# Splitting each weight chunk ahead of a slot's other work, and dropping zero fills under narrowed matmuls

**Profiler page.** How to read it: one execution, slowest core, us unless ns; L and a number is a source line. 1 busy time by engine, 2 the same in 40 slices (tenths; PEclk the granted TensorE clock), 3 DMA queues, 4 the chain that set the end, 5 groups by cost and what they waited for, 6 DMA issues and landing times.

```text
span 2139.1 us, 38050 instructions
## 1 busy us (share of the span) xinstructions
PE 2116.7 (99%) x16496; PEld 1981.5 (93%) x16496; DVE 1469.5 (69%) x1850; ACT 1039.8 (49%) x1418; POOL 29.1 (1%) x53
## 2 busy tenths in 40 slices
PE   7999999999999999999999999999999999999998
PEld 7999999988999999998888999999999999988886
DVE  7766556767767698796665677898666665555665
ACT  6554334444555555453434554665444444454454
POOL 0100000110000000000000000000000000000000
PEclk9999999999999999999999999999999999999999
DMA  9765665675448879796566656866676775555552
GB/s 322 246 218 190 190 214 179 224 241 176 144 158 279 290 237 298 260 317 223 186 208 206 217 174 208 269 226 227 228 260 222 257 235 188 197 190 194 178 207 108
DMA packets 339604, 470.05 MB, mean 220 GB/s; under 512 B 14861, under 2 KB 312621, under 8 KB 326702
## 3 DMA queue, kind: packets, MB, share of 16 engines
q1 hardware_dynamic: 338286, 466.93, 65.1%
q0 software_dynamic: 1152, 0.70, 0.2%
HBM read 464.80 MB, written 2.10 MB: 218 GB/s over the span
## 4 chain that ended last, share of the span: by engine, by line
PE 98%; DVE 1%; ACT 1%; issue 0%; DMA 0%; SPq 0%; ACTq 0%; DVEq 0%
PE ps L2010 71%; PE ps L2021 11%; PE ps L2029 4%; PE ps L2041 1%; PE ps L2099 1%; PE ps L2361 1%; PE ps L2263 1%; PE ps L2301 1%; PE ps L2295 1%; PE ps L1965 1%; PE ps L2159 0%; PE ps L2180 0%; PE ps L2372 0%; PE ps L2384 0%; PE ps L2385 0%; PE ps L2324 0%
## 5 line engine op out<-in xcount | busy, mean ns | idle before, releaser
L1224 DVE TENSOR_TENSOR wlo<-raw,whi 128x1024 fp32r<-128x1024 f32 (+1 forms) x668 | 813.0, 1220 | 461.4 <-ACT whi L619 455.6
L619 ACT ACTIVATE whi<-raw 128x1024 fp32r<-128x1024 f32 (+1 forms) x668 | 705.1, 1056 | 641.8 <-PE ps L2010 476.4
L2010 PE MATMUL ps<-f_hi,whi 128*128 128x256 f32 x2112 | 422.0, 281 | 0.0
L2010 PE MATMUL ps<-f_lo,whi 128*128 128x256 f32 x2112 | 412.9, 277 | 0.0
L2010 PE MATMUL ps<-f_hi,wlo 128*128 128x256 f32 x2112 | 412.7, 277 | 0.0
L2010 PEld LDWEIGHTS ps<-f_hi,whi 128*128 128x128 f32 x2112 | 320.3, 188 | 11.5 <-issue 9.2
L2010 PEld LDWEIGHTS ps<-f_lo,whi 128*128 128x128 f32 x2112 | 319.1, 188 | 0.0
L2010 PEld LDWEIGHTS ps<-f_hi,wlo 128*128 128x128 f32 x2112 | 319.1, 188 | 0.0
L2010 PE MATMUL ps<-phi,whi 128*128 128x256 f32 (+2 forms) x1440 | 301.3, 290 | 0.5 <-DVE wlo L1224 0.4
L2010 PE MATMUL ps<-plo,whi 128*128 128x256 f32 (+2 forms) x1440 | 288.5, 282 | 0.0
L2010 PE MATMUL ps<-phi,wlo 128*128 128x256 f32 (+2 forms) x1440 | 288.2, 281 | 0.0
(11 more groups left out here) (386 smaller groups left out, 2617.6 us busy)
## 6 DMA issues: line engine op xcount, KB each, us to landing
raw<-w_in_dram SPq DMA_DIRECT2D x151, 1024.0 KB, 7.3
raw<-ada_w_dram SPq DMA_DIRECT2D x96, 1024.0 KB, 4.9
raw<-ffn_w_up_dram SPq DMA_DIRECT2D x88, 1024.0 KB, 5.1
raw<-ffn_w_down_dram SPq DMA_DIRECT2D x44, 1024.0 KB, 5.1
raw<-w_out_dram SPq DMA_DIRECT2D x32, 1024.0 KB, 7.4
raw<-w_branch_dram SPq DMA_DIRECT2D x16, 1024.0 KB, 8.0
arena<-xT_dram SPq DMA_DIRECT2D x4, 544.0 KB, 7.2
arena<-ctxT_dram SPq DMA_DIRECT2D x4, 512.0 KB, 8.1
```

The costliest lines, as they stand in the source:

```text
L619: nc.scalar.activation(whi[slot_of(c)][:, 0:w], src, ACT.Copy).then_inc(S("split_hi"), 1)
L1224: v.tensor_tensor(wlo[slot_of(c)][:, 0:w], src, whi[slot_of(c)][:, 0:w].bitcast(F32), ALU.subtract).then_inc(S("split_lo"), 1)
L2010: l = mm(ps[2 * p + h][0:m, b:b + tt.stop - tt.start], wx[:, k], x[:, xi, tt], start=first, stop=last)
```

**Starting point.**

| | before |
|---|---|
| time, median of 3 runs (lowest to highest) | 2137.37 us (2137.14 to 2141.16) |
| time of the profiled execution | 2141.16 us |
| span of the profiled execution | 2139.1 us |
| TensorE matmul / weight load busy | 2116.7 us (99%) / 1981.5 us (93%) |
| VectorE busy | 1469.5 us (69%) |
| ScalarE busy | 1039.8 us (49%) |
| GpSimd busy | 29.1 us (1%) |
| DMA | 470.05 MB, 220 GB/s mean |
| granted TensorE clock, mean | 0.997 |

**Computes.**

```python
def hybrid_layer(x, ...):                 # first block
    h = rms_norm(x, norm_g)
    proj = h @ w_in                        # q_a k_a v_a z_a q_i k_i w_i q_b f_b i_b z_b gates
    ...
    o_a = dsa_attention(q, k, v, qi, ki, wi, chunk_ids, topk)
    y_a = o_a.reshape(B, T, BRANCH_WIDTH) * jax.nn.silu(z_a)
    ...
    o_b = hgrn2_chunkwise(qb, 1.0 - f, vb, jnp.log(f)).astype(x.dtype)
    ...
    p = jnp.einsum('btnc,ncd->btnd', y, w_branch)
    g = jax.nn.sigmoid(gates.reshape(B, T, N_BRANCH, D))
    return x + jnp.sum(g * p, axis=2) @ w_out

def second_block(x, c, ctx, ...):
    mod = (s_lat @ ada_w[l] + ada_b[l])[:, None, :]
    ...
    h = modulate(rmsnorm(x, norm1_g[l]), sh1, sc1)
    q, k, v, f, hy = split_projection(h @ w_in[l])
    a = neighbourhood_attention(heads(q), heads(k), heads(v), kc_h, vc_h, na_rpb[l])
    y = merge_groups(a, fourier_mix(f), hyena_mix(hy, ...), mix_norm_g[l])
    x = x + g1 * (y @ w_out[l])
    x = x + g2 * conv_gated_mlp(modulate(rmsnorm(x, norm2_g[l]), sh2, sc2), *ffn)
    return rmsnorm(x, final_norm_g)
```

**Modification.** The split of chunk c+4 moves from the end of the slot to its beginning on ScalarE and on VectorE: ahead of the read-out of a finished unit, and ahead of all side work. The zero fills of KDT, v_b, v_a, PT, hid and w3 and the waits for them go, and the matmuls that read those operands contract over the 16 or 64 rows that hold data. One further wait goes, that of the odd early units of the gated MLP for `cv_all`.

```diff
--- before.py
+++ after.py
@@ -555,15 +555,10 @@
 
             nc.gpsimd.memset(ones32[:, :], 1.0).then_inc(S("cst_zero"), 1)
 
-            nc.gpsimd.memset(KDT[:, :, 0:128], 0.0).then_inc(S("cst_zero"), 1)
-
             pool.wait_ge(S("pl_lo"), 16)
             nc.gpsimd.memset(attn, 0.0).then_inc(S("hg_zero"), 1)
             nc.gpsimd.memset(Qt, 0.0).then_inc(S("hg_zero"), 1)
             nc.gpsimd.memset(Kt, 0.0).then_inc(S("hg_zero"), 1)
-            pool.wait_ge(S("mm"), START["QB"])
-            nc.gpsimd.memset(v_b[:, 0, :], 0.0).then_inc(S("cst_zero"), 1)
-            nc.gpsimd.memset(v_a[:, 0, :], 0.0).then_inc(S("cst_zero"), 1)
 
 
             pool.wait_ge(S("hg_mean"), 4)
@@ -580,13 +575,6 @@
                 for o, n in pairs:
                     nc.gpsimd.dma_start(partner[o:o + n, c % 2, 0:w], chunk[o + n:o + 2 * n, :]).then_inc(S(f"nk_rot{c % 2}"), 16)
                     nc.gpsimd.dma_start(partner[o + n:o + 2 * n, c % 2, 0:w], chunk[o:o + n, :]).then_inc(S(f"nk_rot{c % 2}"), 16)
-            pool.wait_ge(S("x_mean"), 2)
-            nc.gpsimd.memset(PT[:, :, 0:128], 0.0).then_inc(S("hg_zero"), 1)
-            pool.wait_ge(S("mm"), START["F"])
-            nc.gpsimd.memset(hid[64:128, :], 0.0).then_inc(S("hg_zero"), 1)
-            pool.wait_ge(S("pl_lo"), 32)
-            pool.wait_ge(S("ada_sum"), 1)
-            nc.gpsimd.memset(w3[64:128, :], 0.0).then_inc(S("hg_zero"), 1)
 
 
         @block.scalar
@@ -798,8 +786,6 @@
             def tokens_of(n):
 
                 dst, k = (v_b, n) if n < 8 else (v_a, n - 8)
-                if n == 0:
-                    act.wait_ge(S("cst_zero"), 6)
                 act.wait_ge(S("vt_tp"), n + 1)
                 nc.scalar.activation(dst[0:META, 0, 128 * k:128 * k + 128], ps[6][0:META, 0:128], ACT.Copy)
                 nc.scalar.activation(dst[:, 1:3, 128 * k:128 * k + 128], rx(ps[6][:, 128:384], 2), ACT.Copy).then_inc(S("vt_tok"), 1)
@@ -810,6 +796,8 @@
                 name, _, i = UNITS[u]
                 if q == 0 and u + 1 < len(UNITS) and UNITS[u + 1][1] == "DN":
                     down_hi(u + 1)
+                if c + 4 < CHUNKS:
+                    hi(c + 4)
                 if c + 1 == C0[u + 1]:
                     if name == "L":
                         glu_mid(u)
@@ -855,8 +843,6 @@
                 h = s - S_KDT
                 if 0 <= h < 8:
                     act.wait_ge(S("kd_tp"), h + 1)
-                    if h == 0:
-                        act.wait_ge(S("cst_zero"), 4)
                     if h >= 2:
                         act.wait_ge(S("kd_mm"), h - 1)
                     nc.scalar.activation(KDT[0:META, h % 2, 0:128], ps[4 + h % 2][0:META, 0:128], ACT.Copy)
@@ -913,8 +899,6 @@
                 b = s - S_AT - 4
                 if 0 <= b < 16:
                     act.wait_ge(S("at_tp"), b + 1)
-                    if b == 0:
-                        act.wait_ge(S("hg_zero"), 5)
                     if b >= 2:
                         act.wait_ge(S("at_pv"), b - 1)
                     nc.scalar.activation(PT[0:META, b % 2, 0:128], ps[6][0:META, 0:128], ACT.Copy)
@@ -983,8 +967,6 @@
                     nc.scalar.activation(wi[:, :, :], rx(ps[6][:, 0:32], 2), ACT.Copy, scale=16 ** -0.5 * 64 ** -0.5).then_inc(S("wi_set"), 1)
                 recurrence(c)
                 attention(c)
-                if c + 4 < CHUNKS:
-                    hi(c + 4)
 
             wait_evacs(act, U0["GB"] + 7)
             def context(s):
@@ -1381,8 +1359,6 @@
                     dve.wait_ge(S("mm"), C0[u])
                     if i:
                         dve.wait_ge(S("gate_sum"), i)
-                    if i % 2 == 1:
-                        dve.wait_ge(S("cv_all"), 12 + i + 1)
                     for h in range(2):
                         v.tensor_copy(shw[:, h:h + 1], ps[2 * p + h][:, 256:257])
                     for h in range(2):
@@ -1437,6 +1413,8 @@
                 name, _, i = UNITS[u]
                 if q == 0 and u + 1 < len(UNITS) and UNITS[u + 1][1] == "DN":
                     down_lo(u + 1)
+                if c + 4 < CHUNKS:
+                    lo(c + 4)
                 if c + 1 == C0[u + 1]:
                     if name == "FB":
                         forget(u, i)
@@ -1681,8 +1659,6 @@
                 first_planes(c)
                 recurrence(c)
                 attention(c)
-                if c + 4 < CHUNKS:
-                    lo(c + 4)
                 ada_half(c)
 
             def context(s):
@@ -2113,7 +2085,7 @@
                     pe.wait_ge(S("kd_t"), h + 1)
                     pe.wait_ge(S("vt_tok"), 8)
                     vb = slice(128 * h, 128 * h + 128)
-                    mm(ps[4 + h % 2][:, 256:384], KDT[:, h % 2, 0:128], v_b[:, 0, vb], start=True, stop=True)
+                    mm(ps[4 + h % 2][:, 256:384], KDT[0:META, h % 2, 0:128], v_b[0:META, 0, vb], start=True, stop=True)
                     mm(ps[4 + h % 2][:, 384:512], KDT[:, h % 2, 128:256], v_b[:, 1, vb], start=True, stop=True).then_inc(S("kd_mm"), 1)
                 g = s - S_OUT
                 if 0 <= g < 4:
@@ -2169,7 +2141,7 @@
                         pe.wait_ge(S("att_out"), b - 1)
                     g = slice(128 * (h // 2), 128 * (h // 2) + 128)
                     o = ps[4 + (b + 1) % 2][:, 272:400]
-                    mm(o, v_a[:, 0, g], PT[:, b % 2, 0:128], start=True, stop=False)
+                    mm(o, v_a[0:META, 0, g], PT[0:META, b % 2, 0:128], start=True, stop=False)
                     mm(o, v_a[:, 1, g], PT[:, b % 2, 128:256], start=False, stop=False)
                     mm(o, v_a[:, 2, g], PT[:, b % 2, 256:384], start=False, stop=True).then_inc(S("at_pv"), 1)
                 if 0 <= a < 16:
@@ -2245,14 +2217,13 @@
                         if s == S_FIL + 9 * o + 2 * t:
                             pe.wait_ge(S("sin"), 2)
                             pe.wait_ge(S("fil_in"), 80)
-                            pe.wait_ge(S("hg_zero"), 7)
                             if t == 1:
                                 pe.wait_ge(S("fil"), 2 * o + 1)
                             elif o == 1:
                                 pe.wait_ge(S("nyq"), 1)
                             for d in range(2):
                                 c = 512 * (2 * o + d)
-                                l = mm(ps[4 + d][:, :], hid[:, 128 * t:128 * t + 128], w3[:, c:c + 512], start=True, stop=True)
+                                l = mm(ps[4 + d][:, :], hid[0:64, 128 * t:128 * t + 128], w3[0:64, c:c + 512], start=True, stop=True)
                             l.then_inc(S("fil_mm"), 1)
                     m = s - S_FIL - 9 * o - 4
                     if 0 <= m < 4:
```

**Estimate beforehand.** TensorE was taken to bound the kernel, with 2116.7 of 2139.1 us matmul time. Terms of -0.4 us for weights, +0.5 for late operands and 0 for memsets gave 2137.5 us, range 2130 to 2148 us.

**Outcome.** New time over old: 1.006, so slower.

| | before | after |
|---|---|---|
| median | 2137.37 us | 2151.63 us |
| lowest to highest of 5 runs | 2137.07 to 2141.16 us | 2149.98 to 2152.38 us |
| profiled execution: time, span | 2141.16, 2139.1 us | 2151.62, 2149.7 us |

The ratio is 1.006, with a 95% interval of 1.0046 to 1.0074: the change made the kernel slower, by 10 to 16 us. The two profiled spans differ by 10.6 us.

The account below looks back on a forecast made before the run.

Parts of the forecast that it names:

- the narrower contractions keep their columns, so I count nothing for them: Matmuls on TensorE cut to the rows holding data: claimed to cost or gain nothing, as their column counts stay.
- waiting for weights: TensorE's waits for the split weights sum to 12.7 us; splitting earlier was claimed to gain only 0.4 us.
- the low plane of the merged branches: First chunks of the first output projection: tightest late operand found, claimed to cost perhaps 0.5 us.
- The slack of 3.8 us forecast for the exponential in the neighbourhood stage: Exponential moves from 1268.70 to about 1270.9; TensorE transposes its result at 1275.6, so 3.8 us of slack stay.
- The zero fills: Memsets dropped from GpSimd's 29.1 us of work: claimed to change the time by 0, as GpSimd is hardly waited for.
- The strongest way to a slower kernel: Late operands stop TensorE by 0.3 us in some 50 slots, 15 us, to 2152 us; slower by over 0.2%: 0.20.

**Why the prediction was wrong.**

The kernel was forecast at 2137.5 us, within 2130 to 2148 us, and took 2151.63 us, against 2137.37 us before. The main cause is the narrowing of contractions to 16 and 64 rows: at 28 places of the trace the weight loads fall back by 0.39 us each, or a little less, 10.58 us of the 10.65 us between the two profiled spans. With that half of the change alone the kernel took 2151.2 us, and with the other half alone, the new order of the splits, 2140.24 us, beside 2138.88 us for the kernel before on the same chip.

**The step that failed: "the narrower contractions keep their columns, so I count nothing for them".** The time of a matmul by itself is indeed the same: two 16-row loads that follow one another are 0.108 us apart, no more than those of 128 rows. What the step left out is the neighbours. TensorE normally loads the next weights while the present matmul streams: in these traces a load mostly starts 0.003 us after the start of the matmul ahead of it. When the row count goes from 128 to 16 or 64, or back, the load starts later: 0.209 us after the start of a 256-column matmul, 0.198 us after a narrowed 128-column one, 0.517 us after a 512-column one. Taking off the time for which each streams (0.118, 0.108 and 0.428 us, the usual steps of such loads), 0.09 us is left in all three. So at a change of row count the next load waits until the stream is over and 0.09 us longer. The narrowed parts stand singly among products of 128 rows (16 of the probabilities by the values, 8 of the decayed keys by the values, and 4 slots with two filter products each), so nearly every one of the 28 places pays twice, 0.386 us in all at most of them and 10.58 us in sum. The forecast priced the matmul and not the change between matmuls.

The price could have been read before the change. The kernel before has other contractions over 64 rows between chunks of 128 rows, L2159, the indexer products of the first attention, two in each of 16 slots. There too the step into the narrow loads is 0.45 us in place of 0.23 us (start us, us):

```profile
508.04 0.30 PEld L2010 LDWEIGHTS ps<-plo,whi 128*128 128x128 f32 x2
508.26 0.31 PEld L2010 LDWEIGHTS ps<-phi,wlo 128*128 128x128 f32 x2
508.71 0.30 PEld L2159 LDWEIGHTS ps<-arena 64*128 64x128 f32 x4
```

**Where the limit lies.** At 96 rows the kernel took 2139.7 us and the loads kept their steps, at 64 and at 16 rows they did not. So the limit is between 64 and 96 rows. The Trainium skill, "TensorEngine Tiling (Array Packing)", section "Tiling Modes", lists row tilings of 64 and of 32 rows beside the full 128, and states: "Changing tiling mode (not just tile) drains the TensorE". The traces agree, with 0.39 us for a change and the change back, and the three row counts fall on the sides that this list gives them. That the array really switches such a mode here is the reading of the Trainium skill; the runs show the delay, its limit and its neighbours.

**The order of the splits: near in the sum, off in both terms.** The forecast was that putting the splits first gains 0.4 us of waiting for weights and costs about 0.5 us by the low plane of the merged branches. The gain was read from the waits of the matmuls alone. In the kernel before the weight loads wait too, 3.9 us in 7 waits, for the low part of a chunk. Most of that hides behind the matmuls, but not these two:

```profile
645.01 0.30 PEld L2010 LDWEIGHTS ps<-phi,whi 128*128 128x128 f32 x2 [0.29 <-DVE wlo L1224]
654.22 0.30 PEld L2010 LDWEIGHTS ps<-phi,whi 128*128 128x128 f32 x2 [0.58 <-DVE wlo L1224]
```

After the change these gaps are gone, with one of 0.10 us between them, and the loads there come 1.10 us nearer together. The cost was larger as well: the loads fall back by 0.57 us at the plane named, by 0.40 us at the Fourier mix and by 0.30 us at an early low plane (`e_lo`) that the forecast did not name. So the order cost about 0.2 us where 0.1 us was forecast, with both terms less than half of what was measured; that they cancel is luck. With the order alone the loads fell back by another 0.7 us at the filters and by 0.3 us more at the Fourier mix, and the balance is 1.2 us, which the medians do not resolve (ratio 1.0004, 0.9995 to 1.0014). The slack of 3.8 us forecast for the exponential in the neighbourhood stage was met: after the change it ends, with the read of its sum, at 1282.20, and TensorE transposes it at 1285.97.

```profile
1281.39 0.71 ACT L1094 ACTIVATE arena<-arena,small 128x512 f32<-128x512 f32 x1
...
1282.01 0.19 ACT L1094 ACTIVATION_READ_ACCUMULATOR arena<-arena,small 128x1 f32 x1
...
1285.97 0.47 PEld L2343 LDWEIGHTS ps<-ident,arena 128*128 128x128 f32 x4
```

**The zero fills: right.** Dropping them took 4.0 us off GpSimd's 29.1 us and nothing off the time that shows. The kernel with the narrowing alone drops the fills too, and the wait for `cv_all`; its span grew by 10.3 us, and its 28 places hold 10.58 us.

**The other side.** The strongest way to a slower kernel was put at 2152 us, close to what was measured, but for another reason: 15 us of TensorE waiting for late operands. With the order alone the matmuls' waits for late operands summed to 1.2 us. A true number with a false mechanism would have led to the wrong repair, since putting the old order back leaves the kernel at 2151.2 us. A reader sees which it is by the page: late operands would stand in the waits of TensorE's matmuls, and these did not grow (12.7 us before, 12.4 us after), while its busy time grew by 10.9 us. The late load shows as a longer matmul: the first record of a narrowed pair lasts 0.37 us in place of 0.27 us, and the mean of the pair 321 ns in place of 272 ns.

**What stays open.** The medians differ by 14.3 us at first and by 12.3 us in the second comparison, the traces by 10.3 to 10.6 us. The rest goes with the granted clock, which falls to half for a few us in some executions (last section). At a like mean of 0.997 the kernel with the narrowing alone took 2151.2 us (4 executions) and the kernel before 2140.44 us (8), 10.8 us less. That mean stands in 14 of 16 executions with contractions over 16 or 64 rows and in 14 of 40 without; why is open. So is the 0.5 us by which the loads fall back around the filters, with 96 rows too.

**What to carry to other kernels.**

Before cutting a contraction to the rows that hold data, look at what stands before and behind it on TensorE. A lone product of 16 rows, or two of 64 rows in a row, among products of 128 cost 0.39 us here, for each place, where zero rows cost nothing on TensorE and the fills ran on an idle GpSimd; cutting to 96 rows cost nothing that stood clear of the spread (2139.7 against 2138.88 us). If narrow products are needed, put those of one row count next to each other: the two filter products of a slot paid once. A kernel that already mixes row counts shows the price in the steps between its weight loads. Read the waits of the weight loads beside those of the matmuls. And where TensorE is busy 99% of the time, compare its busy time and the steps between its weight loads in the two traces, as a loss there shows in no wait.

**What the runs showed of the hardware that was not expected.**

Near 367 us TensorE executes 32 matmuls of one column each, in about 4 us. While they run or just behind them the granted clock falls to half, 1.2 GHz, in five of the six traces, half as long with the order alone as in the other four, and not in the trace of the kernel with 96 rows. What decides it these runs do not show. The kernel before (window, PE busy, PEld busy, DVE, ACT, POOL, clock, DMA share, GB/s):

```profile
360.00:370.00 10.00, 10.00 (x83) 9.92 (x83) 6.46 (x6) 2.81 (x4) 1.14 (x2) 0.99 0.75 253
370.00:372.00 2.00, 2.00 (x9) 1.88 (x9) 0.00 (x0) 0.00 (x0) 0.00 (x0) 0.50 1.02 320
372.00:374.00 2.00, 2.00 (x10) 1.88 (x10) 1.07 (x1) 1.43 (x2) 0.00 (x0) 0.50 0.05 17
374.00:376.00 2.00, 2.00 (x10) 2.00 (x10) 1.96 (x3) 0.00 (x0) 0.40 (x1) 0.50 0.00 0
376.00:378.00 2.00, 2.00 (x16) 1.29 (x15) 1.59 (x4) 0.61 (x3) 0.56 (x2) 0.83 0.07 17
```

The kernel with 96 rows, at the same place:

```profile
370.00:372.00 2.00, 2.00 (x17) 1.96 (x16) 1.09 (x1) 1.43 (x2) 0.00 (x0) 1.00 0.56 178
372.00:374.00 2.00, 2.00 (x19) 1.30 (x18) 1.96 (x3) 0.60 (x3) 0.41 (x1) 1.00 0.02 6
```

TensorE does 9 to 10 matmuls in 2 us at half clock and 17 to 19 at full clock. The load-by-load difference of the two traces jumps by 3.1 us across this place, nearly the whole 3.3 us between their spans (2135.8 and 2139.1). The 20 executions of the kernel before beside the experiments go with it: 2137.3 to 2137.9 us at a mean clock of 0.999 (4), 2138.7 to 2139.2 at 0.998 (8), 2138.9 to 2141.2 at 0.997 (8). So a difference of a few us has to be read at like clock.
